# A hybrid attention / RG-LRU / convolution backbone on 8 cores: the order of the attention tiles, and a mask added only where it masks

## The chip, the cores and the metric

One Trainium2 chip, eight NeuronCores, one program on all of them and no traffic between them. Cores 0 to 3 (die 0) each compute one latent sequence of 1024 tokens; cores 4 to 7 (die 1) each compute four context sequences of 256 tokens, laid end to end as 1024. What differs is in the inputs (mask, rotary tables, a flag). The metric is the device time of one launch on the slowest core, in microseconds (us).

## The reference, cut to what matters

Two layers. In each, a projection gives q (8 heads of 64), k and v (2 heads of 64, so four query heads share one); attention, an RG-LRU branch and a convolution branch run from the same projection, are merged, and a ConvFFN follows. The attention is

```python
s_ctx  = jnp.einsum('bqhgd,bkhd->bhgqk', qj, kc)            # all 512 context keys
s_band = jnp.where(mj, jnp.einsum('bqhgd,bkhd->bhgqk', qj, kj), NEG_INF)   # |key - query| <= 128
p = jax.nn.softmax(jnp.concatenate([s_ctx, s_band, sink_logit], axis=-1), axis=-1)
return p[..., :n_ctx] @ vc + p[..., n_ctx:n_ctx + 3 * ATTN_BLOCK] @ vj
```

with the band taken in blocks of 128 queries against the block before, the same and the block after. In the same block no key is further than 127 from its query, so there the mask is all ones. Context sequences see all keys of their own 256 tokens instead; the kernel gives them the same code, with zero context keys that a bias switches off and a mask that is on or off by whole blocks of 128.

## The kernel before, in words

Everything is kept transposed: features on the 128 partitions, 1024 tokens along the free axis, in two halves (`th`) of 512 tokens. The order of each engine's work is written out by hand, engine by engine, and semaphores tie the five lists together.

**Start-up.** GpSimd (POOL) issues the weight loads in a fixed order through one queue into four slots (`pool_weights`, line 177 is the helper that issues). Before anything else it issues four `w_mod` tiles, then `ropec`, `ropes` and `maskb`; the `w_in_ext` tiles come after, when slots come free. SyncE (SP) loads x. TensorE transposes x, computes the modulation from the `w_mod` tiles, ScalarE (ACT) writes the modulated bf16 input hT (half 0 first, chunk by chunk), and `pe_attn_in` projects it: for each half the chunks k, v, q0 to q3, xb0 to xb3, eight 128x512 matmuls each. The first waits for the first `w_in_ext` tile and the chunks of hT of its half.

**Attention** (`att_tiles`, `pe_scores`, `pe_values`, `pe_attn`, `act_attn`, `dve_attn`). There are eight stretches per layer, one for each of 4 head pairs c and 2 halves th; I call one a half. A half has nine tiles: four context tiles (128 keys against all 512 queries) and five band tiles, key block kb against query blocks jl to jh. For th=0 the band tiles are 256, 384, 384, 256 and 128 queries wide, for th=1 128, 256, 384, 384 and 256. For a tile:

- TensorE, scores: two matmuls with 64 rows each, one per head, into a pair of PSUM banks. Two such pairs exist (`2 * (gi % 2)`), so the scores of tile gi wait until ACT has read tile gi-2. A band tile adds the mask by two more matmuls of 128 rows, identity times `maskb`, over the tile's full width, one per head.
- ACT: one exponential over both heads, to bf16 in one of six buffers.
- TensorE, values: two matmuls of 128 rows that add into two output banks (of three, taken in turn). They run `LAG = 5` tiles behind the scores: in the list, the scores of tile gi are followed by the values of tile gi-5.
- After every odd tile of a half comes a burst of 8 one-column matmuls for the modulation of later stages (`pe_mod`), four bursts a half.
- When the values of the ninth tile are done, VectorE (DVE) takes the half's two banks: a `tensor_scalar` (line 156) and a copy (line 165) for head 0, the same for head 1, a reciprocal (171) and a multiply (153). The half after takes its second output bank from the three when DVE has made the copy of head 0.

```python
tl = [("ctx", kc, 0, 0) for kc in range(4)] + [("band",) + bt for bt in band_tiles(th)]
...
for e_ in range(2):
    ins = pe.matmul(ps[:, e_, 0:n], identb[:], maskb[:, mo:mo + n], start=False, stop=True)
```

All helper calls have the line of the helper: 144 is every matmul, 147 every PE transpose, 150 every ACT activation, 153 `tensor_tensor`, 156 `tensor_scalar`, 165 copies, 171 the reciprocal, 177 DMAs. After the attention DVE finishes the last half, then casts the input of the RG-LRU gates, for which TensorE waits.

Of the kernel before, what the change touches and what calls it, by code (L numbers as in the profile page):

```python
# [22 lines left out]
NEGM = -30000.0  # L23
# [22 lines left out]
def band_tiles(th):  # L46
    out = []
    for kb in range(max(0, 4 * th - 1), min(8, 4 * th + 5)):
        jl = max(4 * th, kb - 1)
        jh = min(4 * th + 3, kb + 1)  # L50
        out.append((kb, jl, jh))
    return out


MASK_OFF = {}
_m = 0
for _th in range(2):
    for (_kb, _jl, _jh) in band_tiles(_th):
        MASK_OFF[(_th, _kb)] = _m
        _m += 128 * (_jh - _jl + 1)  # L60
MASK_COLS = _m

# [148 lines left out]
def build_program():  # L213
# [3 lines left out]
    def din(name, shape, dt=F32):  # L217
        return nc.dram_tensor(name, list(shape), dt, kind="ExternalInput").ap()
# [4 lines left out]
    def sb(name, shape, dt):  # L223
        return es.enter_context(nc.sbuf_tensor("sb_" + name, list(shape), dt))
# [8 lines left out]
    ropes_d = din("ropes", [128, T])  # L233
    maskb_d = din("maskb", [128, MASK_COLS])
    ident_d = din("ident", [128, 128])
# [16 lines left out]
    identb = sb("identb", [128, 128], BF16)  # L252
# [14 lines left out]
    ropes = sb("ropes", [128, T], BF16)  # L267
    maskb = sb("maskb", [128, MASK_COLS], BF16)
    lruw = sb("lruw", [128, 16, 128], BF16)
# [34 lines left out]
    def abf(off, shape):  # L304
        n = int(np.prod(shape[1:]))
        return shaped(arena_b[0:shape[0], off // 2:off // 2 + n], shape[1:])
# [7 lines left out]
    def tsl(th):  # L314
        return slice(th * 512, (th + 1) * 512)
# [8 lines left out]
    qT = abf(0, [128, 4, T])  # L324
    kT = abf(8192, [128, 2, T])
# [164 lines left out]
    att_tiles = []  # L490
    for c in range(4):
        for th in range(2):
            tl = [("ctx", kc, 0, 0) for kc in range(4)] + [("band",) + bt for bt in band_tiles(th)]
            for ti, t_ in enumerate(tl):
                att_tiles.append((c, th, ti, len(tl), t_))
    NT = len(att_tiles)
# [15 lines left out]
    def pe_pair_at(pe, group, b0):  # L512
        for b in (b0, b0 + 1):
            before = banks.held.get(b)
            if before in by_act.value:
                pe.wait_ge(by_act, before)
            if before in by_dve.value:
                pe.wait_ge(by_dve, before)
            banks.held[b] = group
        banks.of[group] = b0  # L520
        return psum[:, b0:b0 + 2, :]
# [55 lines left out]
    def pe_scores(pe, l, gi):  # L577
        c, th, ti, ntl, (kind, kb, jl, jh) = att_tiles[gi]
        g = c // 2
        pe.wait_ge(rot_ok, (l, "q%d" % c, th))  # L580
        ps = pe_pair_at(pe, ("S", l, gi), 2 * (gi % 2))
        ver = [0 if e_ == g else 1 for e_ in range(2)]
        own = [slice(64 * e_, 64 * e_ + 64) for e_ in range(2)]
        if kind == "ctx":
            pe.wait_ge(by_act, ("ck", l, 1))
            for e_ in range(2):
                ins = pe.matmul(ps[:, e_, :], ckT[own[e_], ver[e_], kb * 128:(kb + 1) * 128], qT[own[e_], c, tsl(th)],
                                start=True, stop=True)
        else:
            pe.wait_ge(rot_ok, (l, "kA", 1))  # L590
            pe.wait_ge(ld["mask"], 0)
            n = (jh - jl + 1) * 128
            mo = MASK_OFF[(th, kb)]
            for e_ in range(2):
                pe.matmul(ps[:, e_, 0:n], kT[own[e_], ver[e_], kb * 128:(kb + 1) * 128], qT[own[e_], c, jl * 128:(jh + 1) * 128],
                          start=True, stop=False)
            for e_ in range(2):
                ins = pe.matmul(ps[:, e_, 0:n], identb[:], maskb[:, mo:mo + n], start=False, stop=True)
        ins.then_inc(grp, ("S", l, gi))

    def pe_values(pe, l, gi):
# [18 lines left out]
    def pe_attn(pe, l):  # L620
        for gi in range(NT + LAG):
            if gi < NT:
                pe_scores(pe, l, gi)
                c, th, ti = att_tiles[gi][:3]
                if ti % 2 == 1:
                    pe_mod(pe, l, 4 + 2 * c + th, (ti // 2,))
            if gi >= LAG:
                pe_values(pe, l, gi - LAG)
# [1047 lines left out]


def _mask_table(sample):
    m = np.zeros((128, MASK_COLS), np.float32)
    k = np.arange(128)[:, None]  # L1680
    for th in range(2):
        for (kb, jl, jh) in band_tiles(th):
            off = MASK_OFF[(th, kb)]
            for j in range(jl, jh + 1):
                q = np.arange(128)[None, :]
                if sample:
                    ok = np.abs((kb * 128 + k) - (j * 128 + q)) <= 128
                else:
                    ok = np.broadcast_to(np.array(kb // 2 == j // 2), (128, 128))
                m[:, off + (j - jl) * 128: off + (j - jl + 1) * 128] = np.where(ok, 0.0, NEGM)  # L1690
    return m


def _weight_tile(mats, w_in_ext, name):
# [93 lines left out]
def make_in_maps(inp):  # L1788
# [8 lines left out]
    rc_s, rs_s = _rope_tables(True)  # L1797
    rc_p, rs_p = _rope_tables(False)
    mk_s = _mask_table(True)
    mk_p = _mask_table(False)  # L1800
    maps = []
    for core in range(8):
# [55 lines left out]
```

## Time and profile before

| what | before |
|---|---|
| times of three runs, us | 1403.34, 1407.3, 1558.75; median 1407.3 |
| span of the profiled execution, slowest core (core 1), us | 1405.4 |
| spans of the eight cores, us | 1394.4 to 1405.4 |
| busy in that span: PE, DVE, ACT, POOL | 86%, 59%, 50%, 19% |
| mean granted TensorE clock, cores | 0.927 to 0.939 |

The profiled execution has no time of its own beside its span; the two closest runs lie 2.1 us below and 1.9 us above it. PE is TensorE's matmuls, PEld its weight loads, which run beside them. The end of a matmul is modelled, so PE's busy share counts the drain of the last of a group.

### The profile page before, as it was taken

The numbers are of one execution on the slowest core, as the hardware profiler recorded it, in microseconds if no ns is written. First come the engines' busy times: TensorE is split into PE (matmuls) and PEld (weight loads), VectorE is DVE, ScalarE is ACT, GpSimd is POOL, SyncE is SP. The second block draws the span as 40 slices with busy tenths as digits, with TensorE's granted clock in tenths as the row PEclk, the third lists the DMA queues.
The fourth block names the chain that finished last, engine by engine and source line by source line (L and its number), as shares of the span: only waits on it lengthen the run. The fifth ranks groups of instructions, "written<-read, shape, count | busy, mean of one in ns | idle before, by whom it ended". The sixth has DMA issues, their size and how long they took to land.

```text
span 1405.4 us, 18977 instructions; the slowest of 8 cores (1394.4 to 1405.4 us)
## 1 busy us (share of the span) xinstructions
PE 1208.6 (86%) x6578; PEld 544.8 (39%) x6578; DVE 827.6 (59%) x1129; ACT 696.5 (50%) x844; POOL 262.9 (19%) x269
## 2 busy tenths in 40 slices
PE   4298976868999799999997986759999979999994
PEld 3143322323444244444443332224344434444443
DVE  2074757747444788883277565884544488886144
ACT  2327746635224766443363674665442676544253
POOL 1330022400000023331014002340000003333000
PEclk8599987989999899999999998799999989999997
DMA  9998635352345335442058861331435514653002
GB/s 207 157 118 143 111 61 99 82 104 46 68 86 102 60 62 101 94 79 42 0 105 112 136 113 21 81 74 28 79 68 98 93 24 95 118 102 52 11 1 120
DMA packets 63437, 117.82 MB, mean 84 GB/s; under 512 B 11184, under 2 KB 46448, under 8 KB 59504
## 3 DMA queue, kind: packets, MB, share of 16 engines
q0 software_dynamic: 46480, 95.10, 40.5%
q1 hardware_dynamic: 16864, 21.50, 5.5%
q8 instruction: 55, 0.90, 0.2%
q14 instruction: 38, 0.31, 0.1%
HBM read 196.01 MB, written 6.32 MB: 144 GB/s over the span
## 4 chain that ended last, share of the span: by engine, by line
PE 69%; DVE 11%; issue 8%; ACT 6%; DMA 4%; SPq 1%; POOL 0%; DVEq 0%; ACTq 0%; POOLq 0%
PE ps L144 68%; ACT sb_arena L150 4%; DVE sb_xT L153 3%; DVE sb_arena L153 2%; DMA sb_wsl<-w_in_ext 2%; DMA sb_arena<-x 2%; SPq L177 1%; DVE sb_arena L165 1%; ACT L150 1%; PE ps L147 1%; DVE sb_arena L171 1%; DVE sb_arena L159 1%; DVE sb_xT L159 1%; DVE sb_arena L168 1%; ACT sb_confT L150 1%
## 5 line engine op out<-in xcount | busy, mean ns | idle before, releaser
L144 PE MATMUL ps<-sb_hT,sb_wsl 128*128 128x512 bf16 x2752 | 628.3, 390 | 25.4 <-DMA sb_wsl<-w_in_ext 13.3
L144 PEld LDWEIGHTS ps<-sb_hT,sb_wsl 128*128 128x128 bf16 x2752 | 274.1, 100 | 377.4 <-issue 73.3
L159 DVE SCALAR_TENSOR_TENSOR sb_arena<-ps,sb_vecs,sb_arena 128x1020 f32<-128x1020 f32 x176 | 220.1, 1273 | 48.1 <-ACT sb_arena L150 48.1
L150 ACT ACTIVATE sb_arena<-ps,sb_vecs 128x1024 f32<-128x1024 f32 x104 | 123.6, 1190 | 151.6 <-PE ps L144 69.9
L159 DVE SCALAR_TENSOR_TENSOR sb_arena<-sb_arena,ps 128x512 f32<-128x512 f32 x96 | 65.4, 685 | 134.0 <-PE ps L144 133.9
L144 PE MATMUL ps<-sb_arena 128*128 128x512 bf16 (+7 forms) x608 | 124.2, 338 | 20.3 <-ACT sb_arena L150 15.3
L150 ACT ACTIVATE sb_arena<-ps,sb_hbm 128x512 f32<-128x512 f32 x96 | 65.6, 688 | 150.5 <-PE ps L144 150.3
L150 ACT ACTIVATE sb_arena<-ps 128x512 f32<-128x512 f32 (+4 forms) x140 | 88.0, 647 | 103.5 <-PE ps L144 93.9
L150 ACT ACTIVATE sb_arena<-sb_xT 128x512 bf16<-128x512 f32 x128 | 73.1, 621 | 129.0 <-DVE sb_xT L159 122.7
L177 POOL DMA_DIRECT2D sb_wsl<-wts x71 | 39.3, 553 | 486.5 <-PE ps L144 485.1
L159 DVE SCALAR_TENSOR_TENSOR sb_xT<-ps,sb_der,sb_xT 128x512 f32<-128x512 f32 x64 | 47.6, 749 | 121.7 <-PE ps L144 121.7
L153 DVE TENSOR_TENSOR sb_arena<-sb_arena 128x512 f32<-128x512 f32 (+3 forms) x124 | 101.7, 829 | 18.3 <-ACT sb_arena L150 6.7
L153 DVE TENSOR_TENSOR sb_xT<-sb_xT,sb_arena 128x512 f32<-128x512 f32 x128 | 81.6, 688 | 17.1 <-ACT sb_arena L150 14.1
L150 ACT ACTIVATE sb_arena<-sb_arena 128x1024 bf16<-128x1024 f32 (+2 forms) x88 | 84.4, 972 | 5.4 <-DVE sb_arena L156 3.8
L144 PE MATMUL ps<-sb_arena,sb_onesb 128*128 128x512 bf16 x160 | 49.1, 403 | 41.2 <-DVE sb_arena L165 25.1
L144 PEld LDWEIGHTS ps<-sb_arena 128*128 128x128 bf16 (+1 forms) x608 | 40.5, 95 | 84.2 <-issue 76.7
L144 PE MATMUL ps<-sb_arena,sb_wsl 128*128 128x512 bf16 x288 | 69.0, 379 | 0.0
L150 ACT ACTIVATE sb_arena<-ps,sb_ctxb 128x1024 bf16<-128x1024 f32 x64 | 66.1, 1115 | 5.3 <-PE ps L144 5.3
L150 ACT ACT_TABLE_LOAD x30 | 38.5, 1283 | 50.6 <-PE ps L144 42.1
L156 DVE TENSOR_SCALAR sb_arena<-ps,sb_esink 64x512 f32<-64x512 f32 x32 | 24.0, 750 | 66.8 <-PE ps L144 65.9
L144 PE MATMUL ps<-sb_arena,sb_lruw 128*128 128x512 bf16 x64 | 23.9, 506 | 38.9 <-DVE sb_arena L165 23.0
L144 PE MATMUL ps<-sb_confT,sb_wsl 128*128 128x512 bf16 x192 | 51.6, 400 | 3.7 <-ACT sb_confT L150 3.7
(109 smaller groups left out, 1307.4 us busy)
## 6 DMA issues: line engine op xcount, KB each, us to landing
sb_wsl<-wts POOLq DMA_DIRECT2D x30, 1024.0 KB, 8.7
sb_wsl<-w_mod POOLq DMA_DIRECT2D x24, 1024.0 KB, 11.4
sb_wsl<-wts POOLq DMA_DIRECT2D x16, 768.0 KB, 7.3
sb_upad<-sb_confT SPq DMA_DIRECT2D x128, 71.3 KB, 2.1
sb_wsl<-wts POOLq DMA_DIRECT2D x16, 384.0 KB, 6.6
sb_arena<-wts POOLq DMA_DIRECT2D x8, 704.0 KB, 11.3
sb_wsl<-wts POOLq DMA_DIRECT2D x8, 704.0 KB, 6.4
sb_arena<-x SPq DMA_DIRECT2D x8, 512.0 KB, 17.7
```

The source lines that it names most:

```text
L144: return Ins(self.e and self.e.matmul(out, lhsT, rhs, start=start, stop=stop))
L147: return Ins(self.e and self.e.transpose(out=out, in_=in_, identity=identity))
L150: return Ins(self.e and self.e.activation(out=out, in_=in_, func=func, **kw))
L153: return Ins(self.e and self.e.tensor_tensor(out=out, in0=in0, in1=in1, op=op))
L156: return Ins(self.e and self.e.tensor_scalar(out=out, in0=in0, scalar1=scalar1, scalar2=scalar2, op0=op0, op1=op1))
L159: return Ins(self.e and self.e.scalar_tensor_tensor(out=out, in0=in0, scalar=scalar, in1=in1, op0=op0, op1=op1))
L165: return Ins(self.e and self.e.tensor_copy(out=out, in_=in_))
L168: return Ins(self.e and self.e.stream_shuffle(out=out, in_=in_, mask=mask))
L171: return Ins(self.e and self.e.reciprocal(out=out, in_=in_))
L177: return Ins(self.e and self.e.dma_start(out=out, in_=in_))
```

## The change

Two edits. The tile list of a half puts a context tile and a band tile in turn, and the fifth band tile last. The mask is added only in the blocks other than the diagonal one (`far`): one or two blocks of 128 columns instead of one to three; where there are two, they lie 256 columns apart in the bank, and one matmul writes both through a strided output. The mask table shrinks from 2816 to 512 columns, one pair of triangles for odd key blocks and one for even.

```diff
-MASK_OFF = {}
...
-MASK_COLS = _m
+MASK_COLS = 512
...
-            tl = [("ctx", kc, 0, 0) for kc in range(4)] + [("band",) + bt for bt in band_tiles(th)]
+            bt = [("band",) + b for b in band_tiles(th)]
+            tl = [t_ for kc in range(4) for t_ in (("ctx", kc, 0, 0), bt[kc])] + bt[4:]
...
-            mo = MASK_OFF[(th, kb)]
+            far = [j for j in range(jl, jh + 1) if j != kb]
+            mo = ((kb + 1) % 2) * 256 + (0 if far[0] < kb else 128)
             for e_ in range(2):
-                pe.matmul(ps[:, e_, 0:n], kT[own[e_], ver[e_], kb * 128:(kb + 1) * 128], qT[own[e_], c, jl * 128:(jh + 1) * 128],
-                          start=True, stop=False)
+                ins = pe.matmul(ps[:, e_, 0:n], kT[own[e_], ver[e_], kb * 128:(kb + 1) * 128], qT[own[e_], c, jl * 128:(jh + 1) * 128],
+                                start=True, stop=False)
             for e_ in range(2):
-                ins = pe.matmul(ps[:, e_, 0:n], identb[:], maskb[:, mo:mo + n], start=False, stop=True)
+                blocks = ps[:, e_, 0:n].rearrange("p (j t) -> p j t", t=128)[:, far[0] - jl:far[-1] - jl + 1:2, :]
+                ins = pe.matmul(blocks, identb[:], maskb[:, mo:mo + 128 * len(far)], start=False, stop=True)
...
 def _mask_table(sample):
-    m = np.zeros((128, MASK_COLS), np.float32)
+    m = np.zeros((128, 4, 128), np.float32)
     k = np.arange(128)[:, None]
...
+    q = np.arange(128)[None, :]
+    for odd in range(2):
+        if sample:
+            after, before = k <= q, k >= q
+        else:
+            after, before = np.full((128, 128), odd == 0), np.full((128, 128), odd == 1)
+        m[:, 2 * odd] = np.where(after, 0.0, NEGM)
+        m[:, 2 * odd + 1] = np.where(before, 0.0, NEGM)
+    return m.reshape(128, MASK_COLS)
```

## Rows read from the trace of the kernel before

**Rows 1.** The page, part 4: the chain that ended last, by engine
```profile
PE 69%; DVE 11%; issue 8%; ACT 6%; DMA 4%; SPq 1%; POOL 0%; DVEq 0%; ACTq 0%; POOLq 0%
```

**Rows 2.** Windows: layer 0's attention, two halves of it, layer 1's
```profile
104.80:187.60 82.80, 73.37 (x630) 31.55 (x628) 49.48 (x44) 57.93 (x73) 9.49 (x12) 0.96 0.77 123
...
126.64:146.10 19.46, 17.45 (x159) 7.54 (x158) 13.83 (x13) 14.45 (x18) 1.75 (x2) 1.00 0.70 110
...
769.30:856.00 86.70, 74.08 (x620) 31.51 (x620) 54.69 (x48) 57.02 (x72) 9.73 (x10) 0.94 0.68 115
```

**Rows 3.** Waits in layer 0's attention: waiter <- releaser: us, times, longest
```profile
ACT sb_arena L150 <- PE ps L144: 22.7, 40, 1.5
PE ps L144 <- ACT sb_arena L150: 6.7, 20, 0.9
PE ps L144 <- DVE sb_arena L165: 1.5, 7, 0.2
```

**Rows 4.** Timeline of ACT: one half and the start of the next
```profile
126.64 4.13 ACT L150 ACTIVATE sb_arena<-ps,sb_ctxb 128x1024 bf16<-128x1024 f32 x4 [0.16 <-PE ps L144]
...
131.83 0.81 ACT L150 ACTIVATE sb_arena<-ps 128x768 bf16<-128x768 f32 x1 [0.57 <-PE ps L144]
...
136.32 4.13 ACT L150 ACTIVATE sb_arena<-ps,sb_ctxb 128x1024 bf16<-128x1024 f32 x4 [0.38 <-PE ps L144]
```

**Rows 5.** Timeline of PE: start, us to last end; projection, then one half
```profile
76.65 23.91 PE L144 MATMUL ps<-sb_hT,sb_wsl 128*128 128x512 bf16 x110
...
130.91 0.34 PE L144 MATMUL ps<-sb_arena 64*128 64x384 bf16 x2 [0.18 <-ACT sb_arena L150]
131.18 0.50 PE L144 MATMUL ps<-sb_maskb,sb_identb 128*128 128x384 bf16 x2
131.52 0.34 PE L144 MATMUL ps<-sb_scond,sb_wsl 128*128 128x1 bf16 x8
...
132.35 0.64 PE L144 MATMUL ps<-sb_arena 128*128 128x512 bf16 x3 [0.25 <-DVE sb_arena L165]
```

**Rows 6.** Single matmuls, ns: the masks (min/median/max), 64-row scores of 384
```profile
L144 PE MATMUL ps<-sb_maskb,sb_identb x160: 219/283/528, 108.6 to 846.8; 128*128 128x256 bf16 x64, 128*128 128x384 bf16 x64, 128*128 128x128 bf16 x32
...
L144 PE MATMUL ps<-sb_arena 64*128 64x384 bf16 x8 | 1.3, 331 | 0.2 <-ACT sb_arena L150 0.2
```

**Rows 7.** Timeline of DVE: the end of one half
```profile
130.74 0.75 DVE L156 TENSOR_SCALAR sb_arena<-ps,sb_esink 64x512 f32<-64x512 f32 x1 [2.78 <-PE ps L144]
131.52 0.68 DVE L165 COPY sb_arena<-ps 64x512 f32<-64x512 f32 x1
...
137.26 0.69 DVE L153 TENSOR_TENSOR sb_attnT<-sb_arena 128x512 bf16<-128x512 f32 x1 [0.17 <-DVE sb_arena L171]
```

**Rows 8.** The chain that ended last: the end of layer 0's attention
```profile
182.14 3.36 DVE sb_arena L171
...
189.53 3.36 DVE sb_arena L171
```

**Rows 9.** Start-up: timeline of POOL, ACT and PE
```profile
5.73 0.58 POOL L177 DMA_DIRECT2D sb_ropes<-ropes  x1
6.26 0.58 POOL L177 DMA_DIRECT2D sb_maskb<-maskb  x1
...
36.77 1.78 POOL L177 DMA_DIRECT2D sb_wsl<-w_in_ext  x2 [29.93 <-PE ps L144]
...
51.28 11.38 ACT L150 ACTIVATE sb_hT<-sb_xT,sb_modT,sb_der 128x512 bf16<-128x512 f32 x16 [16.06 <-DVE sb_der L156]
...
63.85 26.34 PE L144 MATMUL ps<-sb_hT,sb_wsl 128*128 128x512 bf16 x112 [13.33 <-DMA sb_wsl<-w_in_ext]
```

**Rows 10.** Start-up: DMA issues: KB each, us from issue to landing
```profile
sb_ropes<-ropes POOLq DMA_DIRECT2D x1, 256.0 KB, 46.2
sb_maskb<-maskb POOLq DMA_DIRECT2D x1, 704.0 KB, 49.8
...
sb_wsl<-w_in_ext POOLq DMA_DIRECT2D x1, 1024.0 KB, 26.7
```

More of the change, by code:

```diff
@@ L52, in band_tiles @@
     return out
-MASK_OFF = {}
[L56 to L60, printed above, removed]
-MASK_COLS = _m
+MASK_COLS = 512
 def weight_tiles():
@@ L1678, in _mask_table @@
 def _mask_table(sample):
-    m = np.zeros((128, MASK_COLS), np.float32)
+    m = np.zeros((128, 4, 128), np.float32)
     k = np.arange(128)[:, None]
[L1681 to L1691, printed above, removed]
+    q = np.arange(128)[None, :]
[7 more added lines that the diff above has]
+    return m.reshape(128, MASK_COLS)
 def _weight_tile(mats, w_in_ext, name):
```

## The prediction

> **What bounds the kernel now.** I read the chain of work that ended last first: TensorE holds 69% of it [rows 1], so what shortens TensorE's list, or its waits, is worth time where TensorE is the one that runs. Then I asked for windows. The attention takes 82.8 us in layer 0 and 86.7 us in layer 1, 12% of the span together [rows 2]. Inside, two halves (one of each kind) take 19.46 us, and there no engine is busy throughout: PE 17.45, ACT 14.45, DVE 13.83 [rows 2]. The waits say how that comes: ACT waits 22.7 us a layer for PE, and PE 6.7 us for ACT and 1.5 us for DVE [rows 3]. The timeline of ACT puts these in places [rows 4]: a half starts with four context exponentials back to back in 4.13 us (the last ends 1.12 after its start, so they follow each other by 1.0), with hardly a pause; the other 5.55 us of its 9.68 us belong to five band exponentials of 0.4 to 0.8 each, every one after an idle time that a matmul ends. So ACT bounds the four context tiles and TensorE the five band tiles. Because the values run five tiles late, the band scores, with their masks, meet the expensive 512-wide context values, and the light context scores meet the light band values.
>
> **TensorE's work in two halves, before.** 110 matmuls of 512 columns take 23.91 us with the 0.38 of the last one, 0.216 each or 0.42 ns a column [rows 5]. The two 64-row score matmuls of a tile run at the same time: 0.34 for both where one alone takes 0.331 [rows 5, 6]. The masks don't: two of 384 columns take 0.50, the second starting 0.17 after the first [rows 5]. Between 64-row and 128-row work something is lost: the masks start 0.27 after the pair that needs 0.16, so 0.11; the pair behind the values of 132.35 starts at 132.99 - 0.33 = 132.66, that is 0.31 after a matmul that needs 0.216, so 0.10 [rows 5, 6]. A `pe_mod` burst is 0.34 with its last matmul's 0.16, so 0.2 on the stream [rows 5]. Columns of two halves, which hold 22 band blocks: context scores 8 x 512 = 4096 (a pair counts once), band scores 22 x 128 = 2816, masks 2 x 2816 = 5632, values 16 x 512 + 5632 = 13824; 26368 in all, 11.1 us. With 8 bursts (1.6) and 18 pairs at 0.2 (3.6) it is 16.3 us, so 3.1 of 19.46 us are waits. That closes with the waits: (6.7 + 1.5) / 4 = 2.05 us, plus about 7 waits x 0.16 us of a modelled matmul end that counts as busy, 1.1 us.
>
> **Edit 1, the thin mask.** Of 22 blocks 14 stay: th=0 keeps 1, 2, 2, 1, 1 and th=1 keeps 1, 1, 2, 2, 1. That takes 2 x 8 x 128 = 2048 columns off two halves, 0.86 us; the count of matmuls and weight loads is unchanged (160 mask matmuls, 64 of 384, 64 of 256, 32 of 128 columns [rows 6]). TensorE's work is then 15.5 us. A mask of two blocks writes 128 columns, skips 128 and writes 128. No row has such an output, so its cost has bounds: 0.11 us as for 256 contiguous columns, or nothing saved at all, 0.17 us as for the 384 of today (4 such tiles x 2 heads in two halves, 0.5 us). I take the first, since within each block the columns are as contiguous as in the 128-column masks whose minimum is 0.219 [rows 6].
>
> **Edit 2, the order.** Nothing is added; the steps of the list get other partners. Now a step is scores of tile i and values of tile i-5. TensorE's work per step (pair 0.2 + columns, masks, burst behind odd tiles, values), th=0: 0.85, 0.95, 0.85, 1.11, 0.63, 1.22, 0.63, 1.06, 0.69; th=1: 0.85, 0.90, 0.85, 0.85, 0.52, 1.22, 0.52, 1.22, 0.64. For example the sixth of th=0: pair 0.2 + 0.16, masks 2 x 0.11, burst 0.2, context values 0.43. ACT needs 1.0 for a context tile and 0.8, 0.6 or 0.4 for a band tile, so 1.4 to 1.8 for two neighbours, where TensorE needs 1.69 to 1.96 in th=0 and 1.70 to 1.75 in th=1. Over two tiles TensorE is nearly always the slower one; with two bank pairs it can be one tile ahead, no more, so some waits stay at the light steps (0.5 to 0.6 against ACT's 1.0). What is late next is DVE. The second value matmul of a half's first tile needs the bank that the half before gives up with its first copy. From the start of the ninth tile's first value matmul that takes: the matmul 0.28 (256 columns) or 0.22, 0.1 to the `tensor_scalar`, and from its start at 130.74 to the release at 132.35 1.61 us [rows 5 to 7], 1.99 or 1.93 in all. TensorE has for that time two ninth values, a 384 pair, two masks, a burst and one context value: 0.22 + 0.36 + 0.22 + 0.2 + 0.22 = 1.21, or 1.10. So it waits 0.78 and 0.83, 1.6 in two halves, and behind it stand the scores of the next context tile, which ACT takes only after its own band tile. What stays for ACT lies between nothing and today's 3.1 - 0.8 = 2.3 us (the waits for DVE are 0.25 and 0.20 now, with their 0.16 each). I take 0.55, near the low end by the step table. Two halves: 15.5 + 1.6 + 0.55 = 17.65 us, 1.8 less.
>
> **Ends of a stage.** The end is a chain on DVE: reciprocals of the last two halves start 7.4 us apart [rows 8], that is DVE's whole work for a half, so the last half's tail is as long as now, and only what lies ahead of the seventh half's release is shortened: 67 of 72 steps, 3.7 pairs of halves. 3.7 x 1.8 = 6.7 us a layer, 13.4 in both. The first band tile is now needed as the second tile. Its rotated keys and the mask are long there (the mask lands at 6.26 + 49.8 = 56.1 [rows 9, 10], attention starts at 104), so the earlier need costs nothing; a late one would cost at most the 4 steps by which it moves, 4 us. In its first steps each stage runs at half clock (mean 0.96 and 0.94 [rows 2]); I leave that length as it is. DVE's work of 13.83 us in two halves stays under 17.65. The weight tiles of the stage need not come faster than the DMA engines move them: their share is 0.70 [rows 2], and becomes 0.78.
>
> **The smaller table.** `maskb` stands in POOL's queue ahead of the `w_in_ext` tile for which TensorE waits 13.33 us [rows 9]. The queue works in order: `ropes` lands at 5.73 + 46.2 = 51.9, `maskb` at 56.1, the tile at 36.77 + 26.7 = 63.5, and TensorE starts at 63.85 [rows 9, 10]. 2816 columns take 4.1 us; 512 take 0.75. The tile lands 3.4 us earlier, at 60.1. Half 0 of hT is done by then: 16 activations from 51.28 in 11.38 us, the first 8 by 57.0 [rows 9]; all later tiles of the queue move up by the same. TensorE runs without a pause of weight from there to the attention, so I count 3.4 us; the bounds are 0 (some other input is last) and 4.1.
>
> **Sum.** 13.4 + 3.4 = 16.8 us. From the profiled span, 1405.4, that gives 1388.6; this execution stands 1.9 us under the median of the runs, 1407.3, so the time is 1390.5 us, 1.2% less.
>
> **Rivals.**
> A. *DVE's release takes the place of ACT's waits.* TensorE comes out of the wait late, ACT drains, and 3.1 us of waits stay in two halves as now; only the columns count: 0.86 x 3.7 x 2 = 6.4, plus 3.4: 1397.5 us. For it: the wait for DVE grows from 0.45 to 1.6 by my own count. Against: ACT's waits stem from tiles of one kind in a row, and these are gone. Chance 0.17.
> B. *The strided output is slow, and the kernel slower than before.* 64 mask matmuls (2 tiles a half, 16 halves, 2 heads) write two pieces. If the gap stops the stream, each costs more than 0.11 us, right on TensorE's list in its fullest steps. The gain is spent at 16.8 / 64 = 0.26 us more each; at 0.54 us each, five times the contiguous price, it is 27.5 - 16.8 = 10.7 us slower: 1418. No row speaks for it; none excludes it. Chance 0.04. The Trainium skill has a rule against this edit (Advanced Engine Details and Errata, PSUM Cachelines): "Any non-contiguous AP significantly slows down matmuls". The same section wants every two consecutive elements contiguous, which runs of 128 columns are; by this second sentence nothing is lost, and by the first the time is B's.
> C. *The half-clock stretch goes.* With fuller first steps the clock stays up; each layer then gets back up to 3.4 of some 6.8 us: 1390.5 - 6.8 = 1383.7. Chance 0.10.
> D. *The start gives nothing*, because another input is as late as the `w_in_ext` tile (the last of hT is written at 62.7 [rows 9]): 1393.9. Chance 0.10.
> My forecast keeps 0.59.
>
> **Range and chances.** Without ACT waits two halves take 17.1, 2.36 less: 17.5 + 3.4 = 20.9 us, and with C 1379.6. The high end is A without D's 3.4 us, 1401. I give 1380 to 1400. A measurement of this kernel tells about 2%, 28 us, from no change. Faster by more needs C and every wait gone: 0.05. Slower by more needs over 0.7 us extra for each strided matmul: 0.03. Within: 0.92.
>
> **What would show it.** The mask matmuls with two blocks read about 0.27 to 0.28 us each, like today's 256-column ones; far more is B. Two halves in about 17.65 us, with ACT and band tiles in turn, ACT's waits for PE down to half, and PE waiting for DVE's copy (line 165) 0.6 to 0.9 us each time; 18.6 us with long waits is A. `maskb` landing near 52.7, TensorE starting its projection near 60.4; at 63 it is D. Attention stages of about 76 and 80 us. The forecast is wrong if the gain is outside these two stages, or if either stage moves the other way.

## The result, and the profile after

The changed kernel takes 1387.62 us (median of four runs, 1387.1 to 1388.29). Now and then an execution of any kernel is slow, the cores of one die at a lower clock (1558.75 us once for the kernel before), so all times, ratios and median cores from here on are of the fast executions alone: by these the kernel before takes 1403.34 us beside it (1402.39, 1403.34 and 1407.3), 15.7 us more, and the ratio is 0.9878 [0.9864, 0.9893]. The forecast was 1390.5, 16.8 less than the 1407.3 that it started from, which is the highest of these three. The helper lines have moved up by six: 138 is every matmul, 144 ACT, 147 `tensor_tensor`, 150 `tensor_scalar`, 159 copies, 165 the reciprocal, 171 DMAs. First the windows: layer 0's attention, two halves of it, layer 1's attention, on core 4, the slowest. The columns are, as in [rows 2], the length, the busy us (and instructions) of PE, PEld, DVE, ACT and POOL, the granted clock (PEclk), the DMA share and GB/s.

```profile
99.35:183.41 84.06, 68.02 (x620) 30.11 (x627) 57.01 (x48) 59.59 (x73) 12.06 (x13) 0.91 0.86 127
125.60:143.25 17.65, 15.87 (x156) 7.13 (x156) 13.85 (x13) 14.62 (x18) 1.76 (x2) 1.00 0.83 121
756.50:839.81 83.31, 69.49 (x622) 30.62 (x628) 56.95 (x48) 58.34 (x72) 9.90 (x10) 0.91 0.72 121
```

Two halves take 17.65 us, 1.81 less. DVE's and ACT's busy times are nearly those of before (13.85 and 14.62); TensorE's list and the waits shrank. The two whole stages can't be laid beside [rows 2] as they stand: here they run from the first context exponential to the end of the last multiply, while the windows of [rows 2] end 6.2 us ahead of that end in layer 0, and in layer 1 start 1.0 us late and end 0.7 us early. Cut as here, core 1 of the kernel before takes 88.9 and 88.4 us. The waits of layer 0's attention, waiter, releaser, total, times, longest ([rows 3] has the same, but up to 187 us only; to the end of the stage ACT's wait for PE is 25.4 us there and the other two are unchanged):

```profile
ACT sb_arena L144 <- PE ps L138: 17.4, 32, 3.0
PE ps L138 <- DVE sb_arena L159: 6.1, 7, 0.9
...
PE ps L138 <- ACT sb_arena L144: 1.1, 2, 0.9
```

TensorE waits for ACT twice in the whole layer, where it did 20 times, and seven times for DVE's copy, once a half, for 6.1 us instead of 1.5. Lines of PE's timeline from one half of each kind:

```profile
130.59 0.34 PE L138 MATMUL ps<-sb_scond,sb_wsl 128*128 128x1 bf16 x8
130.80 1.28 PE L138 MATMUL ps<-sb_arena 128*128 128x256 bf16 x8
132.01 0.39 PE L138 MATMUL ps<-sb_maskb,sb_identb 128*128 128x256 bf16 x2
132.23 0.34 PE L138 MATMUL ps<-sb_scond,sb_wsl 128*128 128x1 bf16 x8
133.47 1.18 PE L138 MATMUL ps<-sb_arena 128*128 128x512 bf16 x7 [0.90 <-DVE sb_arena L159]
134.59 0.39 PE L138 MATMUL ps<-sb_maskb,sb_identb 128*128 128x256 bf16 x2
...
142.41 1.24 PE L138 MATMUL ps<-sb_arena 128*128 128x512 bf16 x7 [0.84 <-DVE sb_arena L159]
```

The masks of two blocks (128x256, the strided output) take 0.39 for the two and the next work starts 0.22 to 0.23 behind their start, 0.11 us each. All mask matmuls of the run, as in [rows 6], then the 256-column ones alone, before (contiguous) and after (two runs of 128 with a gap), the mean of one in ns behind the busy time:

```profile
L138 PE MATMUL ps<-sb_maskb,sb_identb x160: 219/230/421, 99.3 to 827.6; 128*128 128x128 bf16 x96, 128*128 128x256 bf16 x64
```

```profile
L144 PE MATMUL ps<-sb_maskb,sb_identb 128*128 128x256 bf16 x64 | 13.2, 290 | 0.0
L138 PE MATMUL ps<-sb_maskb,sb_identb 128*128 128x256 bf16 x64 | 13.4, 294 | 0.0
```

**The end of a stage is not as before.** The timeline of DVE, seventh and eighth half of layer 1, core 4, to be laid beside [rows 7]; then POOL's at the same place:

```profile
825.90 0.69 DVE L159 COPY sb_arena<-ps 64x512 f32<-64x512 f32 x1
826.63 3.35 DVE L165 RECIPROCAL sb_arena<-sb_arena 128x512 f32<-128x512 f32 x1
830.15 2.26 DVE L147 TENSOR_TENSOR sb_attnT<-sb_arena 128x512 bf16<-128x512 f32 x1 [0.17 <-DVE sb_arena L165]
832.59 0.75 DVE L150 TENSOR_SCALAR sb_arena<-ps,sb_esink 64x512 f32<-64x512 f32 x1 [0.18 <-DVE sb_attnT L147]
...
835.59 3.35 DVE L165 RECIPROCAL sb_arena<-sb_arena 128x512 f32<-128x512 f32 x1
839.12 0.69 DVE L147 TENSOR_TENSOR sb_attnT<-sb_arena 128x512 bf16<-128x512 f32 x1 [0.17 <-DVE sb_arena L165]
```

```profile
829.96 1.91 POOL L147 TENSOR_TENSOR sb_arena<-sb_stk,sb_vecs 128x1024 bf16<-128x1024 f32 x1 [1.96 <-PE ps L138]
831.83 2.35 POOL L147 TENSOR_TENSOR sb_confT<-sb_stk,sb_vecs 128x1024 bf16<-128x1024 f32 x1
```

The multiply of the seventh half takes 2.26 us instead of 0.69, and all of the last half's work on DVE stands behind it: the reciprocals are 8.96 us apart, where they were 7.4 [rows 8]. POOL builds the diagonal taps of the RG-LRU convolution there (`pool_taps`), as soon as the last value matmul is done, and now starts 0.19 us ahead of the multiply. In the kernel before, on the same core, DVE came first by 0.25 us (DVE, then POOL):

```profile
840.33 0.69 DVE L153 TENSOR_TENSOR sb_attnT<-sb_arena 128x512 bf16<-128x512 f32 x1 [0.17 <-DVE sb_arena L171]
```

```profile
840.58 2.21 POOL L153 TENSOR_TENSOR sb_arena<-sb_stk,sb_vecs 128x1024 bf16<-128x1024 f32 x1 [1.71 <-PE ps L144]
```

It is so on all eight cores and in both layers (2.32 us in layer 0).

**The account.** Core by core the clock of TensorE falls at other moments, so I use medians over the eight cores of each profiled execution ("stage": from its first context exponential to the end of the last multiply, in us; medians of parts don't add up exactly to the median of the whole):

| | projection starts | attention 0 starts | stage 0 | between | stage 1 | after it | span |
|---|---|---|---|---|---|---|---|
| before | 62.4 | 104.3 | 87.93 | 569.7 | 88.34 | 548.6 | 1398.2 |
| after | 58.6 | 100.4 | 82.46 | 570.7 | 83.09 | 547.0 | 1383.9 |

Start-up gives 3.9, the stages 5.5 and 5.25, everything else 0.6.

### The profile page after: what moved, and what is told of

Its sections match the earlier page's. It is cut to its first block, busy times and chain, and to the rows that moved or that the text cites. A ratio compares the mean times of both kernels' runs of the same rounds, so it can differ in the third digit from the quotient of the medians.

```text
span 1386.8 us, 18870 instructions; the slowest of 8 cores (1381.4 to 1386.8 us)
## 1 busy us (share of the span) xinstructions
PE 1189.0 (86%) x6471; PEld 542.0 (39%) x6578; DVE 830.6 (60%) x1129; ACT 697.4 (50%) x844; POOL 264.6 (19%) x269
## 4 chain that ended last, share of the span: by engine, by line
PE 70%; DVE 12%; issue 8%; ACT 6%; DMA 3%; POOL 1%; DVEq 0%; ACTq 0%; POOLq 0%
PE ps L138 69%; DVE sb_xT L147 3%; DMA sb_wsl<-w_mod 3%; ACT sb_arena L144 3%; DVE sb_arena L147 2%; DVE sb_arena L159 1%; ACT L144 1%; ACT sb_hT L144 1%; PE ps L141 1%; DVE sb_arena L153 1%; DVE sb_arena L165 1%; DVE sb_xT L153 1%; DVE sb_arena L150 1%; DVE sb_arena L162 1%; ACT sb_confT L144 1%
## 5 line engine op out<-in xcount | busy, mean ns | idle before, releaser
L138 PE MATMUL ps<-sb_hT,sb_wsl 128*128 128x512 bf16 x2698 | 621.9, 388 | 24.8 <-ACT sb_hT L144 14.5
L138 PE MATMUL ps<-sb_arena 128*128 128x512 bf16 (+7 forms) x590 | 116.9, 345 | 17.1 <-DVE sb_arena L159 12.0
L144 ACT ACTIVATE sb_arena<-ps,sb_ctxb 128x1024 bf16<-128x1024 f32 x64 | 71.3, 1114 | 24.6 <-PE ps L138 24.4
L147 POOL TENSOR_TENSOR sb_arena<-sb_arena 128x1024 f32<-128x1024 f32 (+1 forms) x20 | 42.8, 2159 | 64.4 <-ACT sb_arena L144 63.5
```

What stands on the lines that cost most here:

```text
L138: return Ins(self.e and self.e.matmul(out, lhsT, rhs, start=start, stop=stop))
L144: return Ins(self.e and self.e.activation(out=out, in_=in_, func=func, **kw))
L147: return Ins(self.e and self.e.tensor_tensor(out=out, in0=in0, in1=in1, op=op))
```

## The experiments

A ratio is against the kernel before, run beside the experiment; "median core" is the span of the median core, again the median over a kernel's runs: before 1399.0 to 1399.4, after 1383.8. The kernel after has only its four runs of above, none of them beside an experiment, so experiments are compared with it by ratio and median core. "Kernel 2" is the kernel of experiment 2, and so on.

**1. The order alone.** The kernel before with the new tile list, masks and table as they were.

```diff
-            tl = [("ctx", kc, 0, 0) for kc in range(4)] + [("band",) + bt for bt in band_tiles(th)]
+            bt = [("band",) + b for b in band_tiles(th)]
+            tl = [t_ for kc in range(4) for t_ in (("ctx", kc, 0, 0), bt[kc])] + bt[4:]
```

> The kernel before with the new tile order alone: the mask table and the mask matmuls over the full width stay. Theory (TensorE's work plus waits, from the prediction): in two halves 16.3 us of work, 1.4 us of waits for DVE's copy (0.2 less than with thin masks, since two masks of a 384 tile now fill 0.34 us of that wait in place of 0.22) and some 0.3 us for ACT, so 18.0 us in place of 19.47; 1.45 x 3.7 = 5.4 us a layer, less the 1.6 us by which the multiply of the seventh half is late (a new wait, see the run with the late taps), so 3.8 us a layer and 7.6 in all: near 1397.7 us. The w_in_ext tile lands as before. Rival (the order only moves the waits, all the gain is in the mask): two halves 19.4 us and a time within 2 us of before, 1405.

Measured: ratio 0.9929 [0.9917, 0.9941], 1394.63 us, median core 1389.8. Halves of 8.84 and 9.17 us, 18.01 in two, as expected; stages of 81.90 and 84.56. The time is 3 us better than expected. In layer 1 the multiply of the seventh half is long here too (2.43 us), in layer 0 it is 0.69, and the stages differ accordingly. In layer 1 POOL starts 0.02 us ahead of the multiply, in layer 0 0.04 behind it (and there POOL's operation takes 2.42 instead of 1.91): the collision hangs on hundredths of a microsecond.

**2. The thin mask alone.** The kernel after with the old tile list, so with the small table.

> The changed kernel with the tile order of before: thin masks and the table of 512 columns stay. Theory: TensorE bounds the band tiles, so most of the 0.86 us of mask columns comes off two halves, 18.6 to 18.8 us; 0.75 x 3.7 = 2.8 us a layer, and 3.6 us at the start: 9.1 us in all, near 1396.2 us. Rival (ACT's waits are what counts, and the columns were only filling them): two halves stay at 19.4 and only the start's 3.6 us come: 1401.7.

Measured: ratio 0.9995 [0.9986, 1.0005], nothing. Start-up gains (the projection starts at 58.9 where before has 62.4), stage 0 takes 87.28, but stage 1 91.96, 3.6 more than before. On seven of eight cores three halves of layer 1 take 10.81 to 10.91 us where their kind takes 9.47 on the eighth core. The windows of core 2 show what happens in the first of them (the last but two column is PEclk):

```profile
757.20:768.30 11.10, 9.04 (x70) 3.58 (x68) 0.00 (x0) 7.32 (x10) 0.89 (x1) 0.69 0.95 187
768.30:773.60 5.30, 4.32 (x49) 1.97 (x47) 1.41 (x2) 4.77 (x6) 0.00 (x0) 1.00 1.06 140
773.60:777.00 3.40, 3.22 (x12) 1.07 (x13) 3.31 (x4) 1.01 (x2) 0.00 (x0) 0.50 0.61 91
777.00:779.10 2.10, 2.10 (x21) 0.80 (x19) 1.93 (x2) 1.41 (x2) 0.88 (x1) 1.00 0.00 0
```

TensorE ran light in the 5.3 us of context tiles (4.32 busy, 49 matmuls; ACT 4.77 busy, it bounds these tiles), then the granted clock is 0.50 (1.2 GHz) for 3.4 us that hold the heaviest steps, and 1.00 again. The half loses 1.4 us. In the kernel before the same 5.3 us of core 2 have 4.44 us of PE, with the wider masks of the first band tiles among them, and the clock stays at 1.00. The difference is small, and the eighth core (core 3) keeps its clock in layer 1 with the same instructions, so the load doesn't decide alone. And POOL's taps hit the seventh half's multiply here too, in layer 1 on all cores (2.38 us). Together, stage 1: 3 x 1.4 for the clock and 1.7 for the collision, less 3 x 0.64 for the columns and 0.3 in the first half (11.44 to 11.1), 3.7; measured 3.6. My expectation had counted columns only.

**3. Is it the clock?** Kernel 2 with every pair of context score matmuls issued twice (the same values again), so that TensorE has more to do in just those steps.

```diff
-            for e_ in range(2):
+            for e_ in (0, 1, 0, 1):
                 ins = pe.matmul(ps[:, e_, :], ckT[own[e_], ver[e_], kb * 128:(kb + 1) * 128], qT[own[e_], c, tsl(th)],
```

> The run with thin masks in the order of before, with every context score pair issued twice (the second writes the same values over the first): 0.2 us more for TensorE per context tile, while ACT needs 1.0 us a tile there. In the run with thin masks alone each half of one kind in layer 1 takes 10.85 us in place of 9.47, with the granted clock at half for 3.4 us in each. Theory (thinner masks left TensorE's work so sparse that its clock falls; more work keeps it up): the clock stays up within the stage, the halves are back near 9.5 and 9.4 us, layer 1's attention is some 4.5 us shorter and the time, with more work, is 3 to 5 us shorter, near 1400 us. Rival (the fall has another cause, and the added scores cost what they cost): halves of 10.8 us or more, 1404 us or slower.

Measured: ratio 0.9988 [0.9961, 1.0015]. No half of layer 1 sees a lower clock on any core up to its last value matmul, not even the first, which takes 9.16 us instead of 11.1, and stage 1 falls from 91.96 to 87.91 us, 4.05 where some 4.5 were expected. The 5.3 us ahead of the heavy steps now have 4.81 us of PE. But two halves take 19.48 us where kernel 2 has 18.83 at the full clock, so the copies cost 0.65, not nothing, and stage 0, where little clock had been lost, goes from 87.28 to 89.51. The two cancel; the collision stays (2.38 us). The mechanism holds, my price of the copies was wrong. So the mask's saving of 0.65 us in two halves (19.47 to 18.83) is real, and in the old order the clock takes it back.

**4. The table alone.** The kernel after with its table padded from 512 to the old 2816 columns.

> The changed kernel with the mask table padded back to 2816 columns; the matmuls read the first 512 of them. Theory (the queue works in order): maskb takes 4.1 us again in place of 0.75, the first w_in_ext tile lands 3.4 us later, and the time is 3.6 us longer than the changed kernel: 1391.2 us; everything from the attention on has the same lengths. Rival D (another input is as late): 1387.6, with TensorE starting its projection at the same time.

Measured: ratio 0.9916 [0.9903, 0.9929], 1392.77 us, median core 3.5 us above the kernel after; the mask's DMA has 704 KB and 48.3 us again instead of 128 KB and 45.0. 3.5 us of the gain are the table. Rival D falls.

**5. POOL's taps later.** The kernel after, with the taps waiting for the seventh half's multiply.

```diff
             pool.wait_ge(pv_done, (l, NT - 1, 1))
+            pool.wait_ge(attn_ok, (l, 3, 0))
```

> The changed kernel in which POOL's two products after the attention (the tap matrices of the first two convolutions, 1.9 us each) wait for DVE's multiply of the seventh half. In the changed kernel that multiply reads 2.26 to 2.33 us on every core and in both layers, where it reads 0.69 before, and POOL's first product starts 0.2 us ahead of it. Theory (the two engines get in each other's way on two SBUF operands): the multiply is back at 0.69, the last half ends 1.6 us earlier in each layer, time 1387.6 - 3.1 = 1384.5 us. Rival (the multiply is late for another reason, or the time is made up later): 1387.6 us.

Measured: ratio 0.9877 [0.9862, 0.9892], 1387.45 us (1384.82 to 1389.58), median core 1381.7. DVE's last multiplies of layer 1 and POOL's taps, core 4:

```profile
825.08 0.69 DVE L147 TENSOR_TENSOR sb_attnT<-sb_arena 128x512 bf16<-128x512 f32 x1 [0.17 <-DVE sb_arena L165]
...
832.47 0.69 DVE L147 TENSOR_TENSOR sb_attnT<-sb_arena 128x512 bf16<-128x512 f32 x1 [0.17 <-DVE sb_arena L165]
```

```profile
825.92 1.91 POOL L147 TENSOR_TENSOR sb_arena<-sb_stk,sb_vecs 128x1024 bf16<-128x1024 f32 x1 [3.00 <-DVE sb_attnT L147]
827.79 1.91 POOL L147 TENSOR_TENSOR sb_confT<-sb_stk,sb_vecs 128x1024 bf16<-128x1024 f32 x1
```

The multiplies are 7.39 us apart and 0.69 long; stage 1 loses 1.57 us, just the collision. POOL's second operation takes 1.91 instead of 2.35, so the collision cost both engines. This fits the lock that the Trainium skill describes (SBUF — State Buffer, the section on SBUF's two separate sides): a DVE operation with two SBUF inputs and a GpSimd operation that reads SBUF exclude each other on a shared port pair, and whoever starts first holds it for the whole instruction. By it the multiply would end 0.69 behind the first taps, 829.96 + 1.91 + 0.69 = 832.56; it ended at 832.41. All profiled kernels of this study bear it out: wherever POOL starts first, 0.01 to 0.67 us ahead, the multiply ends 2.45 to 2.46 us behind POOL's start, and where DVE starts first, 0.03 to 0.31 us ahead, POOL's operation ends as long behind DVE's start. Yet the slowest core's time doesn't move. Stage 0 gains only 0.4 us in the medians (82.46 to 82.06), since more of its first halves are long here (10.5 to 10.7 us on five cores, in the kernel after on three), and 1.6 us of the gain are given back in what follows stage 1 (547.0 to 548.6 us); what else keeps the slowest core late stays open (below).

**6. Giving the bank back early.** The other wait left is PE's for DVE's copy. DVE copies the whole first bank in one instruction and releases it; the sink is then added from the copy. The eighth half stays as it was.

```diff
-                    dve.tensor_scalar(rd[own, :], ps[oth, :], esink[own, l, 2 * c + e_:2 * c + e_ + 1], ALU.add).then_inc(rd_ok, (l, c, th, e_))
-                    dve.tensor_copy(ob[own, :], ps[own, :]).then_inc(by_dve, group)
+                    early = e_ == 0 and (c, th) != (3, 1)
+                    if early:
+                        dve.tensor_copy(ob, ps).then_inc(by_dve, group)
+                        dve.wait_ge(by_dve, group)
+                    dve.tensor_scalar(rd[own, :], (ob if early else ps)[oth, :], esink[own, l, 2 * c + e_:2 * c + e_ + 1], ALU.add).then_inc(rd_ok, (l, c, th, e_))
+                    if not early:
+                        dve.wait_ge(rd_ok, (l, c, th, 0))
+                        dve.tensor_copy(ob[own, :], ps[own, :]).then_inc(by_dve, group)
```

> The changed kernel in which DVE first copies the whole first output bank of a half (both the values and the sums, 128 partitions, 0.69 us) and releases it, and then adds the sink to the copied sums; in the last half of a layer the order stays. The bank is free 0.78 us earlier. Theory (TensorE's wait of 0.84 and 0.90 us a half is this release): the waits for the copy fall to under 0.2 us, two halves take 16.2 to 16.6 us in place of 17.65, 1.05 to 1.45 less, times 3.7 and two layers 8 to 11 us: 1377 to 1380 us. Rival (the wait only covers ACT's lag, which then comes to light): two halves stay above 17.2 and the time above 1384.

Measured: ratio 0.9843 [0.981, 0.9876], median core 1374.7, 9.1 us under the kernel after. Two halves take 16.18 to 16.28 us (7.99 to 8.09 and 8.19), stages 78.12 and 78.17. That and the median core's gain are as expected; the time, 1381.88 us, is above the expected 1377 to 1380. POOL now starts 0.60 to 0.67 us ahead of the seventh half's multiply, which takes 1.79 and 1.85 us.

**7. Both**, the early bank and the late taps.

> The early release and POOL's late taps together. The late taps alone made the multiply 0.69 us and the median core's span 2.1 us shorter, with no change that the slowest core's time shows. Theory (the two act at different places, so they add): 1.5 to 3 us under the early release alone, 1375 to 1378 us, with each layer's attention 1.6 us shorter than there. Rival (what the late multiply costs is made up in the stage behind it): the same time as the early release alone, within 1 us.

Measured: ratio 0.9806 [0.9783, 0.9828], 1379.07 us, median core 1373.4, stages 77.31 and 77.06. On the median core this is 1.3 us under kernel 6, and 0.8 and 1.1 us a stage, less than the 1.5 to 3 and the 1.6 that I expected: the multiply of kernel 6 was only 1.1 to 1.2 us too long. Its DVE and the window of two halves, core 4:

```profile
783.86 0.69 DVE L159 COPY sb_arena<-ps 128x512 f32<-128x512 f32 x1 [1.28 <-PE ps L138]
784.66 0.48 DVE L150 TENSOR_SCALAR sb_arena<-sb_arena,sb_esink 64x512 f32<-64x512 f32 x1
785.17 0.75 DVE L150 TENSOR_SCALAR sb_arena<-ps,sb_esink 64x512 f32<-64x512 f32 x1
785.95 0.69 DVE L159 COPY sb_arena<-ps 64x512 f32<-64x512 f32 x1
```

```profile
771.82:788.08 16.26, 16.09 (x157) 7.12 (x156) 13.31 (x13) 14.60 (x18) 1.43 (x2) 1.00 1.04 134
```

A copy of 128 partitions takes the 0.69 of one of 64, the bank is free 0.69 us after the start of DVE's work and not 1.47 (the 0.79 to the copy and its 0.68), and the add from SBUF takes 0.48 where it takes 0.75 from PSUM. PE is busy 16.09 of 16.26 us and waits for nobody: this is TensorE's list itself.

**8. The start-up queue.** The kernel after, with `ropec` and `ropes` issued behind the first `w_in_ext` tile and `maskb` behind the third.

```diff
+        pool_use(pool, ("mod", 0, 1))
         pool.dma_start(ropec[:], ropec_d).then_inc(ld["ropec"], 0)
         pool.dma_start(ropes[:], ropes_d).then_inc(ld["ropes"], 0)
-        pool.dma_start(maskb[:], maskb_d).then_inc(ld["mask"], 0)
-        for j in range(4):
+        for j in range(2, 4):
             pool_use(pool, ("mod", 0, j))
+        pool.dma_start(maskb[:], maskb_d).then_inc(ld["mask"], 0)
```

> The changed kernel with the loads on POOL's queue in another order: ropec and ropes behind the first w_in_ext tile, maskb behind the third. The first tile then lands 3.2 us earlier (2.4 for the tables and 0.75 for the mask). Theory (the queue moves a fixed amount up to the third tile, for which TensorE already waits 0.5 us on some cores): TensorE starts its projection some 3 us earlier but then waits for the third tile, which only gains the 0.75 us of the mask, so the attention starts 0.5 to 1.5 us earlier, near 1386.6 us. Rival (the first tile alone is what counts): attention 3 us earlier, 1384.5 us.

Measured: ratio 0.9877 [0.9851, 0.9903], 1389.35 us, median core 1382.4 (1.4 less). The projection starts 2.8 us earlier (55.8), and 1.4 of these are lost again before the attention (42.38 instead of 40.98 us between the two): a later input binds. Amid the projection TensorE waits 0.85 to 2.60 us for a later `w_in_ext` tile on six cores, where it waits 0.49 and 1.57 us on two in the kernel after. The slowest core gains nothing.

**9. Early bank, late taps and queue together.**

> The version with the early bank and the late taps, and the queue order of the start-up run in front of it (both ropes behind the first input tile, the mask behind the third). Theory: the parts lie in different stretches and add: the median core's span is 1.0 to 1.5 us under that of the early bank with late taps (1373.4 us), the time 1377.7 us, ratio 0.979. Rival: the slowest core takes nothing of it, as with the queue order alone: 1379 us, ratio 0.981.

Measured: ratio 0.982 [0.9805, 0.9834], 1378.63 us, median core 1372.3. The median core has its 1.1 us, the slowest none: the rival held for the time.

**10. The first half, kept warm.** In the kernel after each layer's first half meets a clock at half (core 2, layer 1, windows from the stage's start; the second has PEclk 0.50):

```profile
751.60:754.40 2.80, 1.69 (x26) 1.07 (x24) 0.00 (x0) 2.60 (x3) 0.01 (x1) 0.99 1.18 212
754.40:761.20 6.80, 6.21 (x39) 2.25 (x40) 0.00 (x0) 4.69 (x7) 0.89 (x1) 0.50 1.17 196
```

This kernel is the kernel after with the doubled context scores of experiment 3 in these first nine tiles alone (`for e_ in (0, 1, 0, 1) if gi < 9 else (0, 1)`).

> The changed kernel with every pair of context score matmuls issued twice in the first half of each layer alone (the same values twice). In the changed kernel this half takes 10.23 us in layer 1, with the clock granted at half for 6.8 us of it, and the later halves 8.70 and 8.95 us at the full clock. Theory: the clock falls since TensorE is too lightly loaded in the first steps of a stage; with more work it stays up, the half takes 9.2 to 9.5 us, and the median core's span shrinks by 1.5 to 2 us, to 1382 us; time 1386 us, ratio 0.9865. Rival: the clock falls there whatever TensorE does, and the doubling costs up to 0.4 us a layer: time 1388 to 1389 us, first half 10.3 to 10.6 us.

Measured: ratio 0.9914 [0.9894, 0.9935], 1390.78 us: slower than the kernel after, whose interval ends where this one begins. The same windows of layer 1:

```profile
756.10:758.90 2.80, 1.72 (x26) 1.02 (x26) 0.00 (x0) 2.44 (x3) 0.00 (x0) 1.00 1.15 197
758.90:765.70 6.80, 6.21 (x61) 2.64 (x62) 0.00 (x0) 5.92 (x9) 0.89 (x1) 1.00 1.16 189
```

In this layer the theory holds beyond its numbers: full clock, 61 matmuls in the 6.8 us instead of 39, the half 8.46 us instead of 10.23 on all eight cores, stage 1 81.31 instead of 83.09. But in layer 0 the clock still falls on seven of eight cores (at other moments), that stage takes 83.16 instead of 82.46, and what follows stage 1 takes 548.6 instead of 547.0. The median core stands where it stood, 1383.8, and the cores lie further apart. So both theories missed the time: the mechanism is right in layer 1, and the gain is not kept.

**11. The same on top of 9.**

> Both together: early bank, late taps, queue order, and the doubled context scores in the first half of each layer. Theory: 1.5 to 2 us less than the version without the doubling, on the median core 1370.5 us, time 1376 us, ratio 0.978. Rival: with the shorter wait for VectorE the first steps are fuller anyway, so that nothing is left to save, and the doubling costs 0.3 us a layer: time 1378 to 1379 us.

Measured: ratio 0.9793 [0.9771, 0.9816], 1374.39 us, median core 1368.5, 3.8 below kernel 9: about twice what was expected. Stages 76.19 and 75.31, and what follows is here 2.0 us shorter (549.7 to 547.7), not longer. It is the fastest version of this study, 2.1% under the kernel before, though its interval overlaps that of kernel 9.

## Why the prediction was right, and where it was wrong

- **Two halves in 17.65 us**: measured 17.65 on every core once the clock is full, but that the sum hit exactly is luck. The list alone is 16.26 us (experiment 7), not 15.5; which of its prices is too low was not measured. Waits of TensorE for ACT were put at 0.55 and are gone. Waits for DVE were put at 0.78 and 0.83, and read 0.84 and 0.90, but taking them away is worth 17.65 - 16.26 = 1.39 us, not 1.6. So 0.76 too little stands against 0.55 and 0.21 too much.
- **Columns of the mask**: -0.86 forecast; measured 19.47 - 18.83 = 0.64 in the old order (experiment 2 against the kernel before) and 18.01 - 17.65 = 0.36 in the new one, where part of it only lengthens the wait for DVE. The order alone gives 19.47 - 18.01 = 1.46.
- **Strided output**: 0.11 us for two runs of 128 columns with a gap, the price of 256 contiguous ones (294 ns the mean one with its drain, 290 for contiguous ones before). Rival B falls. Of the two sentences of the Trainium skill quoted there (Advanced Engine Details and Errata, PSUM Cachelines), the one on consecutive elements agrees with this trace and the one on any non-contiguous pattern doesn't hold for this output.
- **Rival A**: the wait for DVE did grow, to 6.1 us a layer, and stayed TensorE's only one in the steady halves. It didn't bring TensorE's waits for ACT back. One sign that I had named missed: ACT's waits for PE went from 22.7 to 17.4 us a layer (25.4 to 17.4 over the whole stage), not down to half. ACT has 14.62 us of work in 17.65, so it must wait some 3 us in two halves.
- **The step that failed: "the last half's tail is as long as now."** It is 1.57 us longer in each layer, since POOL's taps, tied to the last value matmul, now start just ahead of DVE's multiply. The working from the halves was else right: 6.66 - 1.57 = 5.1 us a layer, where 5.5 and 5.25 were measured. The stages were to gain 13.4 and gained 10.75. ("About 76 and 80 us" in the prediction was worked out from the shorter windows of [rows 2]; for whole stages, 87.93 and 88.34 us before, the same sum gives 81.3 and 81.7, and 82.46 and 83.09 were measured.) I had followed DVE's chain and TensorE's list, and not asked what else the earlier last value matmul sets off.
- **Start-up**: 3.4 forecast, 3.5 by experiment 4 (the profiles say 3.8 at the projection, which starts at 58.6; near 60.4 was forecast). `maskb` lands at 6.29 + 45.0 = 51.3 on core 4, where 52.7 was forecast. Rival D's other input is now as late on half of the cores: on cores 2, 4, 5 and 6 the wait ahead of the projection ends with hT and no more with the tile.
- **Rival C**: the half-clock stretch stays in the kernel after (6.8 us in layer 1, PEclk 0.50). The new order doesn't remove it; experiment 10 shows what would.
- **The sum** came out at 16.8, and the median core gained 15.3 to 15.6. The parts say why these are near each other: 2.7 us too much for the stages, 0.5 too little at the start, 0.6 elsewhere; that makes 15.2, by errors that in part cancel (the medians of the two profiled spans are 14.3 apart). In time the kernel after stands 15.7 us under the kernel before beside it, and 16.2 to 18.1 under the 1403.81 to 1405.68 of the kernel before beside the experiments. The time stands 4.7 to 6.3 us above the median core's span in the kernel before, and 3.8 in the kernel after; no part of my sum was about that. The forecast of 1390.5 is 2.9 above what was measured, and its start, 1407.3, was 1.6 to 4.0 above these medians of the kernel before.
- Not foreseen at all: the thin mask alone is worth nothing in time in the old order (experiment 2), because the clock falls and the collision comes, so that the two edits don't add. On the median core they give 9.2 and 1.1 us apart (the 3.5 of the smaller table are in the 1.1) and 15.3 together.

What stays open: why gains on the median core reach the slowest in experiments 6 and 11 and not in 5, 8 and 10, and why the stretch behind stage 1 varies from 547.0 to 549.7 us with the same work. The granted clock there falls at other moments in each kernel. By the clock rows of the traces it stands at half (1.2 GHz) for 69.1 to 69.2 us of that stretch (median core) in the kernels where it takes 547.0 to 547.1, for 70.9 to 71.1 where it takes 548.4 to 548.9, and for 75.2 where it takes 549.6 to 549.7; but for 74.4 in kernel 11, where it takes 547.7. So length and clock go together in all kernels but that one, and that the clock is the cause was not shown.

## What to carry to other kernels

Where two engines bound alternate kinds of tiles, deal the kinds out in turn and look next at who holds the accumulator bank: here the order gave 1.46 us of 19.47, and a release 0.78 us earlier another 1.39. When a stage gets shorter, list everything that its last instruction sets off on other engines, POOL against DVE above all, since a start 0.2 us ahead of the neighbour's cost 1.6 us here. Price removed TensorE work at the clock that is granted afterwards: columns taken from an engine that is already light may be paid back by a clock at half.

## What the runs showed of the hardware that was not expected

- More matmuls made a half shorter: with every context pair issued twice it takes 8.46 instead of 10.23 us, the granted clock at 1.00 (2.4 GHz) where it was 0.50 (1.2 GHz) for 6.8 us.
- A DVE multiply of two fp32 SBUF inputs (128x512) takes 0.69 us alone. When a GpSimd multiply of two SBUF inputs (128x1024, 1.91 us) has started 0.01 to 0.67 us before it, it takes 2.45 to 1.79 us and ends 2.45 to 2.46 us behind the other's start; when DVE is first by 0.03 us, DVE keeps its 0.69 and GpSimd takes 2.42.
- A DVE copy from PSUM of 512 columns takes 0.69 us with 64 partitions and with 128; the add of a scalar takes 0.75 us from PSUM and 0.48 from SBUF.
